# Later weight loads, a buffer moved under a weight slot, and two steps reordered in a two-layer hybrid decoder

**Profile.** How to read it: one execution, slowest core, us unless ns; L and a number is a source line. 1 busy time by engine, 2 the same in 40 slices (tenths; PEclk the granted TensorE clock), 3 DMA queues, 4 the chain that set the end, 5 groups by cost and what they waited for, 6 DMA issues and landing times.

```text
span 1430.7 us, 33696 instructions
## 1 busy us (share of the span) xinstructions
PE 1357.6 (95%) x13568; PEld 1278.8 (89%) x13568; DVE 813.2 (57%) x1215; ACT 589.5 (41%) x969; POOL 49.6 (3%) x126
## 2 busy tenths in 40 slices
PE   5799999999988999999999999999998988999997
PEld 4799999989966989999989999997997777999997
DVE  1644543577895465555464554447789547555444
ACT  2422333453464453334353333335346545333342
POOL 4000000000020000000000000001001000000000
PEclk9899999999999999999999999999999999999999
DMA  9797589589989695567578557966997992655452
GB/s 326 234 279 244 162 256 296 165 253 326 307 243 342 203 333 158 166 183 234 162 244 249 161 163 216 308 202 186 330 332 231 315 310 74 173 161 163 138 166 83
DMA packets 423818, 324.52 MB, mean 227 GB/s; under 512 B 15559, under 2 KB 351719, under 8 KB 423696
## 3 DMA queue, kind: packets, MB, share of 16 engines
q1 hardware_dynamic: 421124, 317.03, 72.8%
q0 software_dynamic: 2272, 5.61, 1.3%
q10 hardware_dynamic: 300, 0.13, 0.0%
HBM read 317.93 MB, written 4.78 MB: 226 GB/s over the span
## 4 chain that ended last, share of the span: by engine, by line
PE 84%; DVE 5%; ACT 3%; DMA 3%; SPq 2%; issue 1%; DVEq 1%; ACTq 0%
PE PS L566 22%; PE PS L568 21%; PE PS L567 21%; PE PS L611 3%; PE PS L590 3%; PE PS L612 3%; PE PS L613 3%; PE PS L798 2%; PE PS L844 2%; SPq L439 1%; DMA direct<-in_cond_w 1%; DMA direct<-in_cache_sb_v 1%; DMA raw<-in_ffn_w_in 1%; SPq L460 1%; DVE w_lo L1557 1%
## 5 line engine op out<-in xcount | busy, mean ns | idle before, releaser
L1557 DVE TENSOR_TENSOR w_lo<-raw,w_hi 128x1024 fp32r<-128x1024 f32 (+1 forms) x368 | 392.6, 1106 | 476.4 <-ACT w_hi L1197 476.0
L1197 ACT ACTIVATE w_hi<-raw 128x1024 fp32r<-128x1024 f32 (+1 forms) x368 | 336.5, 959 | 696.8 <-PE PS L568 597.2
L566 PE MATMUL PS<-a_hi,w_hi 128*128 128x288 f32 x1664 | 496.8, 299 | 0.0
L567 PE MATMUL PS<-a_lo,w_hi 128*128 128x288 f32 x1664 | 490.9, 295 | 0.0
L568 PE MATMUL PS<-a_hi,w_lo 128*128 128x288 f32 x1664 | 489.3, 294 | 0.0
L566 PEld LDWEIGHTS PS<-a_hi,w_hi 128*128 128x128 f32 x1664 | 311.8, 187 | 5.8 <-issue 5.5
L568 PEld LDWEIGHTS PS<-a_hi,w_lo 128*128 128x128 f32 x1664 | 313.3, 188 | 0.0
L567 PEld LDWEIGHTS PS<-a_lo,w_hi 128*128 128x128 f32 x1664 | 312.3, 188 | 0.2
L566 PE MATMUL PS<-h_hi,w_hi 128*128 128x288 f32 x704 | 210.2, 299 | 0.0
L567 PE MATMUL PS<-h_lo,w_hi 128*128 128x288 f32 x704 | 208.9, 297 | 0.0
L568 PE MATMUL PS<-h_hi,w_lo 128*128 128x288 f32 x704 | 208.4, 296 | 0.0
(11 more groups left out here) (307 smaller groups left out, 1170.3 us busy)
## 6 DMA issues: line engine op xcount, KB each, us to landing
raw<-in_ffn_w_in SPq DMA_DIRECT2D x176, 512.0 KB, 5.1
direct<-in_cond_w SPq DMA_DIRECT2D x288, 256.0 KB, 5.1
direct<-in_cache_sb_k SPq DMA_DIRECT2D x128, 256.0 KB, 4.3
direct<-in_cache_sb_v SPq DMA_DIRECT2D x128, 256.0 KB, 4.1
raw<-in_ffn_w_out SPq DMA_DIRECT2D x64, 384.0 KB, 3.4
raw<-in_mix_w_in SPq DMA_DIRECT2D x48, 512.0 KB, 7.3
raw<-in_ffn_w_out SPq DMA_DIRECT2D x64, 320.0 KB, 3.9
raw<-in_mix_w_out SPq DMA_DIRECT2D x16, 512.0 KB, 8.5
```

Of the source, the lines that this page charges most:

```text
L566: pe.matmul(out, whi, hi, start=begins and i == 0, stop=False)
L567: pe.matmul(out, whi, lo, start=False, stop=False)
L1197: act.activation(w_hi[:, s, at_:at_ + n], raw[:, s, at_:at_ + n], ACT.Copy)\
L1557: tt(w_lo[:, s, at_:at_ + n], raw[:, s, at_:at_ + n], w_hi[:, s, at_:at_ + n], ALU.subtract).then_inc(lo_done.sem, 1)
```

**Timings so far.**

| | us |
|---|---|
| median of 3 runs | 1431.49 (1430.37 to 1432.39) |
| the profiled execution's own time | 1432.39 |
| its span in the profile | 1430.7 |
| TensorE (PE) busy | 1357.6 (95% of the span) |
| VectorE (DVE) busy | 813.2 (57%) |
| ScalarE (ACT) busy | 589.5 (41%) |
| 16 DMA engines | 324.52 MB, mean 227 GB/s |

**Computes.**

```python
def mixer(a, w_in, w_out, gla_w2, gla_b, gla_nw, gm_ln_w, gm_ln_b, gm_ws, gm_bs, sb_b,
          gla_s0, past_k, past_v):
    B, L, _ = a.shape
    gq, gk, gv, gg, glr, mu, mv, sq, sk, sv = split_cols(a @ w_in)
    o_gla, s_gla = gla_mixer(gq, gk, gv, gg, glr, gla_w2, gla_b, gla_nw, gla_s0)
    o_gm, v_gm = gmlp_mixer(mu, mv, gm_ln_w, gm_ln_b, gm_ws, gm_bs)
    ...
    o_sb = sb_attend(hs(sq), kk, vv, pos0, sb_b).reshape(B, L, SB_W)
    o = jnp.concatenate([o_gla, o_gm, o_sb], axis=-1) @ w_out
    return o, s_gla, v_gm, k_new, v_new
```

**Modification.** Four things are changed. The buffers `vm` move from the start of `Fm` to slot 1 of `raw`. SyncE loads `mix_w_out` step 0 before value chunk 8 instead of step 0 and 1 before value chunk 4; step 1 is loaded behind all value chunks and behind a wait for the products that read `vm`, and the four modulation chunks that stood around step 2 and between steps 2 and 3 all stand ahead of step 2. TensorE does value chunk 8 ahead of the wait for `new_spread` and `turn_rows(0)`. ScalarE, in step 3 of the input projection, splits the weights of step 5 ahead of its wait for `bias_sum` and of the copies of the bias.

```diff
--- before.py
+++ after.py
@@ -137,6 +137,7 @@
         gvk = tile("gvk", [P, 3, 2 * GW], F32, BASE + 16384)
         a_turn = tile("a_turn", [P, 4 * NPG * 32], F32, BASE + 16384 + 8192)
         a_keys = tile("a_keys", [P, NPG, P], F32, BASE + 16384 + 12288)
+        vm = [tile(f"vm{j}", [NS, B, P], F32, BASE + 8192 + 4096 * j) for j in range(GP)]
         kst = tile("kst", [P, 3, SBW], F32, BASE + 32768)
@@ -209,7 +210,6 @@
         Fm = tile("Fm", [P, NF, T])
-        vm = [tile(f"vm{j}", [NS, B, P], F32, shared + 4096 * j) for j in range(GP)]
         sm0 = tile("sm0", [P, ZG], F32, at[0])
@@ -340,6 +340,7 @@
         gvk_seen = signal("gvk_seen", 2)
+        raw_free = signal("raw_free")
         att_sum = signal("att_sum", 2)
@@ -527,12 +528,14 @@
                 for n in range(NPC):
-                    if n == 4:
-                        for s in range(2):
-                            mix(l, mix_w_out, POS_MO, s, s, s * 256)
+                    if n == 8:
+                        mix(l, mix_w_out, POS_MO, 0, 0, 0)
                     page_chunk(l, cache_sb_v, DP_V, 4 * n, n, n)
+                sp.wait_ge(ds_sum.sem, ds_sum.at(l, GP))
+                sp.sem_inc(raw_free.sem, 1)
+                mix(l, mix_w_out, POS_MO, 1, 1, 256)
+                cond_seam(l, 0, 0, 4)
                 for s in range(2):
-                    cond_seam(l, 0, 2 * s, 2 * s + 2)
                     mix(l, mix_w_out, POS_MO, 2 + s, s, (2 + s) * 256)
@@ -1114,9 +1117,9 @@
                 turn_new(1)
+                value_chunk(8)
                 pe.wait_ge(new_spread.sem, new_spread.at(l, 2))
                 turn_rows(0)
-                value_chunk(8)
                 prompt_sums(2, 0)
@@ -1348,13 +1351,13 @@
                 for j in range(N_MI):
+                    if j + 2 < N_MI:
+                        split(l, POS_MI, j // 2 + 1, j % 2)
                     if j == 3:
                         act.wait_ge(bias_sum.sem, bias_sum.at(l, 1))
                         act.activation(row_bias[:, :], PS[:, 7, NS:NS + 1], ACT.Copy).then_inc(bias_got.sem, 1)
                         act.activation(sb8[:, :], sbb[:, :], ACT.Copy, scale=HD ** 0.5)
                         act.drain()
-                    if j + 2 < N_MI:
-                        split(l, POS_MI, j // 2 + 1, j % 2)
```

**Predicted.** The prediction took TensorE to bound the projection stage, with DMA engines nearly full in the value-page stage. Its terms, 5 + 3 + 0.5 + 0.5 = 9 us, gave 1440.5 us, range 1434.5 to 1446 us.

**After the run.** Slower: a run takes 1.1% more time than it did.

The changed kernel takes 1447.91 us (median, 1442.29 to 1448.25) against 1430.93 us: a ratio of 1.0113, with a 95% interval of 1.0091 to 1.0136. Timed again beside the experiments it took 1447.88 us against 1432.41 us, ratio 1.0102 (1.0075 to 1.0128). It is slower by 15 to 17 us. The forecast was 9 us, and the range ended at 1446.

A forecast was written before the change was run, and what follows sets the result against it.

The forecast's parts named there:

- the copies of the bias behind a late weight load: Input projection, step 3: TensorE gets the bias signal late and stalls about 2.5 us per layer, 5 us in all.
- a projection load moved among the value chunks: Value-page stage: the first output-projection load, 1 MB, enters nearly full DMA engines; 1.5 us per layer, 3 us in all.
- a later turn of rows: Value-page stage: adds 0.6 us where chunk 11 does not absorb it, in layer 1; counted as 0.5 us.
- a late load of output-projection step 2: Output projection: load queues behind 3 MB more, lands near 479 against use near 482; 0 to 1 us, counted 0.5.
- The way to the other side: Value-page stage: stall lets loads catch up, moved load falls into slack before chunk 8; 1432 us, no separate chance given.

**Why the direction was right and the size was wrong.**

Forecast was a slower kernel by 9 us, made of 5 us for the copies of the bias behind a late weight load, 3 us for a projection load moved among the value chunks, 0.5 us for a later turn of rows and 0.5 us for a late load of output-projection step 2. It came out 15 to 17 us slower.

- **The main cause is the late load of output-projection step 2, and this is the step that failed: it was sized at 0.5 us, with the weights split just ahead of their use.** With ScalarE's order already put back, loading step 2 again between the modulation chunks took the kernel from 1443.65 to 1435.4 us: 8.3 us. It needs two things together. The weights of step 1 now can't be loaded until the masked-value buffer, which was moved under them, has been read; and all four modulation chunks then stand ahead of step 2. The order of the modulation chunks alone left the kernel at 1431.8 us, as before, and all other edits without it and without ScalarE's order at 1435.4. That it is step 1's load among those other edits is read from SyncE's queue, which issued step 2 4.9 us later with it; no run takes it alone.
- **What it missed was a slack, counted too large at both ends.** Forecast was a landing near 479 us, 2 us of splitting and a use near 482, so a wait of 0 to 1 us. With ScalarE's order put back the two halves of the weights were taken up at 479.11 and 480.82 us, so the second was split at 481.88 and not at 481. Behind both splits, in ScalarE's program order, stands its readout of step 0's result from PSUM, 1.2 us long, and step 2 writes to that same space. The forecast had no term for it; it ended at 483.09. And TensorE had come to step 2 at 480.96, not near 482. Near 482 is where step 2 begins in the profile of the kernel before, whose output projection began 1.8 us earlier; but there its first 6 us ran at a granted clock of 0.50, and here at 1.00. So TensorE waited 2.27 us, until 483.23, and in layer 1 it waited 2.58. That the readout is what holds step 2 follows from the kernel's waits and these times; no run moved it ahead of the splits.
- **The lower clock behind a wait was left out of every term.** After these two waits, 4.9 us in sum, the granted clock was 0.73 and 0.72 over 6 us, which is 3.3 us in that execution. Over the whole execution the mean granted clock was 0.978 with the late step 2 and 0.981 with the early one, by estimate some 4 us. So by this estimate about half of the 8.3 us is waiting and about half the clock; no run separates them. It did not go so with every wait: with the bias copied late and nothing else changed, the clock fell to 0.50 over 6 us behind a wait of 3.6 us, yet the mean over the whole execution was 0.982, as before.
- **The bias behind the late weights was right in mechanism and near in size.** Forecast: the copy of the bias now stands behind a weight load that lands late, and TensorE stalls for 2.5 us in each layer, 5 us in all. This order alone cost 4.4 us (ratio 1.0031, 1.0016 to 1.0047), and putting it back in the changed kernel gave 4.2 us. The waits vary with the moment at which the weights land: 3.6 and 1.3 us in the profile of this order alone, 4.3 and 2.4 us in one of the change, 2.35 and 2.40 in another. That 5 us and 4.4 us lie so close is in part luck, since the waits seen come to 4.8 to 6.7 us. Keeping the order and giving the bias a place in another PSUM bank, so that nothing waits for its copy, took 1442.53 us, the same as putting the order back.
- **The value-page stage was not contradicted, but it was not told apart.** Forecast: 3 us for the first output-projection load, moved among the value chunks, and 0.5 us for the later turn of rows. With the two causes above taken out, 2.5 us are left (ratio 1.0014, 1.0000 to 1.0028, so perhaps nothing) for the moved loads of steps 0 and 1, the moved buffer and the earlier value chunk 8. The profile of that kernel has a wait of 1.9 us ahead of output-projection step 3 as well, which no term of the forecast holds. In the profile of the change, value chunk 11 of layer 0 waits 1.0 us more (2.14 us against 1.14). Value chunk 8 waits 2.24 us instead of 1.20, in layer 1 likewise: the row turn that stood before it, 0.66 us behind a wait of 0.37 us, had filled part of a wait that does not depend on it. Less the 0.37 us, which are gone, that is 0.7 us in each layer, where 0.5 us in all had been forecast.
- **The way to the other side did not come.** It had been held possible that the stall for the bias lets the value chunks arrive earlier against their use. With the bias copied late and nothing else changed, the wait of 1.14 us ahead of value chunk 11 in layer 0 was gone, but one of 1.09 us stood ahead of a later chunk, and the value chunks waited 1.6 us for their loads as before.

On the queue, the Trainium skill ("DMA: Bandwidth & Descriptors", section "Queues, rings and completion order") says that each DMA engine takes descriptors in the order of their ring. The traces are in line with that: output-projection step 2's weights, issued at 470.55 us with 5 MB of other loads between them and the last value chunk, were there at 479 to 481 us; issued at 465.61 us with 4 MB between, at 476 to 477 us.

**What to carry to other kernels.**

Before a load or a wait is moved, look at what stands behind it in each engine's program order: a 0.15 us copy behind a split that waits for DMA cost 4 us, and a readout of PSUM behind such a split turned half a block's lateness into a stall. Count the slack of a load up to the last instruction that must pass in front of its user, and add up what all edits together take from the same slack, since two edits that are free or nearly so alone can exceed it. For a TensorE stall, price the lower clock behind it as well, and take that price from the mean granted clock of several executions, not from the rows of one.

**What the runs showed of the hardware.**

The stops of TensorE for the bias and for output-projection step 2, 2.3 to 4.3 us long, were mostly followed by a stretch at the lower clock, worth 1.6 to 3.0 us each (6 x 0.27 to 6 x 0.50), though the stop of 2.30 us in layer 0 of the changed kernel was not: the granted clock of the 14 us from 490 on was 1.00. A shorter stop could do it too: the stop of 1.45 us ahead of output-projection step 0 in layer 0 was followed by 6 us at 0.50 in the kernel before, and by 6 us at 1.00 in the kernel with ScalarE's order put back. The same kernel varies with this: executions of the kernel before had 1429.68 us at a mean granted clock of 0.984 and 1437.07 us at 0.977. So a profile of a single execution can mislead about sizes of a few microseconds: the kernel with step 2 loaded early was profiled at 1442.05 us, where its median was 1435.4.
